# Order of the second norm, its modulated tiles and the filler products ahead of the feed-forward stage

**Profiler page.** The page is one execution under the profiler, slowest core; times in us unless marked ns, Lnnn a source line. Parts: engine busy times, 40 slices in busy tenths (PEclk is TensorE's granted clock), DMA queues, the critical chain, the costliest instruction groups (busy, mean ns, idle before and its releaser), DMA issues.

```text
span 574.4 us, 6542 instructions; the slowest of 8 cores (570.0 to 574.4 us)
## 1 busy us (share of the span) xinstructions
PE 549.7 (96%) x2512; PEld 390.3 (68%) x2512; DVE 402.3 (70%) x616; ACT 216.5 (38%) x256; POOL 100.7 (18%) x75
## 2 busy tenths in 40 slices
PE   2989999999999999989999999999999899999996
PEld 1334676768888888849888755455568666888885
DVE  3286968656659999243699888841229997988984
ACT  5564614200000020043110144444457567677762
POOL 0042033422342535000000100073080000000000
PEclk9999999999999999999999999999999999999999
DMA  8996552120411320669883599998769999999920
GB/s 230 331 346 221 137 203 74 73 74 0 152 74 70 146 74 0 219 183 310 273 288 128 179 313 350 339 338 270 268 241 306 348 340 347 346 343 330 335 124 37
DMA packets 21265, 125.80 MB, mean 219 GB/s; under 512 B 2161, under 2 KB 4337, under 8 KB 7410
## 3 DMA queue, kind: packets, MB, share of 16 engines
q1 hardware_dynamic: 19504, 120.62, 61.1%
q10 hardware_dynamic: 1730, 4.76, 2.9%
HBM read 124.85 MB, written 0.52 MB: 218 GB/s over the span
## 4 chain that ended last, share of the span: by engine, by line
PE 85%; DVE 8%; DMA 3%; ACT 2%; issue 1%; POOL 0%; SPq 0%; DVEq 0%; ACTq 0%; POOLq 0%
PE ps L746 15%; PE ps L748 15%; PE ps L747 15%; PE ps L838 11%; PE ps L887 8%; DVE raw_lo L1755 3%; PE ps L613 3%; PE ps L635 2%; PE ps L929 2%; PE ps L643 2%; PE ps L955 2%; DMA xr<-in_xc 2%; PE ps L696 2%; PE ps L697 1%; PE ps L905 1%
## 5 line engine op out<-in xcount | busy, mean ns | idle before, releaser
L1755 DVE TENSOR_TENSOR raw_lo<-raw,raw_hi 128x2048 fp32r<-128x2048 f32 x41 | 93.7, 2291 | 9.2 <-ACT raw_hi L1115 8.0
L1115 ACT ACTIVATE raw_hi<-raw 128x2048 fp32r<-128x2048 f32 x41 | 78.5, 1914 | 16.6 <-PE ps L748 16.6
L838 PE MATMUL ps<-raw,ho 128*128 128x512 f32 x144 | 66.0, 601 | 1.9 <-DMA raw<-in_w 1.9
L746 PE MATMUL ps<-h_hi,whi 128*128 128x512 f32 x128 | 52.2, 407 | 1.3 <-DVE h_lo L1434 0.7
L838 PEld LDWEIGHTS ps<-raw,ho 128*128 128x128 f32 x144 | 26.1, 190 | 37.7 <-issue 33.3
L748 PE MATMUL ps<-h_hi,wlo 128*128 128x512 f32 x128 | 49.9, 390 | 0.0
L747 PE MATMUL ps<-h_lo,whi 128*128 128x512 f32 x128 | 49.8, 389 | 0.0
L887 PEld LDWEIGHTS ps<-ho,raw 128*128 128x128 f32 x384 | 47.1, 190 | 3.8 <-issue 3.8
L887 PE MATMUL ps<-ho,raw 128*128 128x130 f32 (+1 forms) x384 | 47.5, 282 | 0.0
L746 PE MATMUL ps<-whi,h_hi 128*128 128x512 f32 x112 | 43.7, 390 | 0.0
L748 PE MATMUL ps<-whi,h_lo 128*128 128x512 f32 x112 | 43.6, 389 | 0.0
(11 more groups left out here) (252 smaller groups left out, 1019.3 us busy)
## 6 DMA issues: line engine op xcount, KB each, us to landing
raw<-in_w SPq DMA_DIRECT2D x99, 1024.0 KB, 11.0
mod_w<-in_w SPq DMA_DIRECT2D x8, 1024.0 KB, 20.9
xr<-in_xc SPq DMA_DIRECT2D x8, 512.0 KB, 13.0
a_b<-in_bias ACTq DMA_DIRECT2D x8, 320.0 KB, 9.7
xr<-in_xc SPq DMA_DIRECT2D x1, 1024.0 KB, 12.3
modr<-in_gbias ACTq DMA_DIRECT2D x1, 1024.0 KB, 14.2
w_sb<-in_w SPq DMA_DIRECT2D x1, 768.0 KB, 10.5
ho<-in_xc SPq DMA_DIRECT2D x1, 632.0 KB, 14.6
```

The costliest lines, as they stand in the source:

```text
L746: mmul(o, a_hi, b_hi, start=start, stop=False)
L838: mm = mmul(o, x[:, k0 + k, :], place[:, k * width:(k + 1) * width], start=start and k == 0, stop=stop and k == n - 1)
L1115: return nc.scalar.activation(o, i, f, **kw)
L1755: tt(raw_lo[SLOT[WHERE[kind, i]]][:, :], place[:, :], hi_place(kind, i)[:, :].bitcast(F32), ALU.subtract).then_inc(s_lod, 1)
```

**Timings so far.**

| what | value |
|---|---|
| median of 3 runs | 575.68 us (575.37 to 601.53) |
| profiled execution, its own time | 576.19 us |
| its span (slowest of 8 cores) | 574.4 us |
| spans of the 8 cores | 570.0 to 574.4 us |
| granted TensorE clock, mean of each core | 0.998 to 1.0 |
| busy: TensorE, VectorE, ScalarE | 549.7, 402.3, 216.5 us |
| last matmul of the output projection starts | 466.15 us |
| ScalarE's second sum of squares starts, lasts | 468.57, 0.19 us |

**Reference program.**

```python
x = x + g1 * x_mix                      # x_mix = merged @ w_o
h = modulate(rmsnorm(x, g_norm2[l]), sh2, sc2)
a, up = jnp.split(h @ w_ffn_in[l], 2, axis=-1)
x = x + g2 * ((jax.nn.silu(a) * up) @ w_ffn_out[l])
# D_MODEL 1024, D_FF 2816, 1024 tokens, float32
```

**Modification.** Four things. VectorE makes the low part of chunk fi 1 after the first four tiles' h2_lo instead of ahead of the mean, and that of fi 2 after the second four's instead of ahead of the first. The turned tiles go to three banks of PSUM with three signals instead of two banks and two signals; tiles 2 and 3 get scale and shift on VectorE, the other six on ScalarE. ScalarE makes the high part of fi 3 after its tiles instead of ahead of them. The products of constants go from 6 to 4 calls ahead of the turns and from 2 to 1 behind them (a call is two matmuls in the trace), into another bank.

```diff
--- before.py
+++ after.py
@@ -1060,15 +1060,14 @@
                     mm.then_inc(s_used, 1)
 
 
-            keep_running(7, 6)
+            keep_running(2, 4)
             pe.wait_ge(s_x1n, 1)
-            for half in range(2):
-                for k in range(4):
-                    c = 4 * half + k
-                    mm = turn(bank((6, 3)[half])[:, k * P:(k + 1) * P], x1n[:, c * P:(c + 1) * P])
-                mm.then_inc(s_h2tr, 1)
-
-            keep_running(7, 2)
+            for c in range(KT):
+                mm = turn(bank(H2_BANK[c])[:, c % 4 * P:(c % 4 + 1) * P], x1n[:, c * P:(c + 1) * P])
+                if c in (1, 3, 7):
+                    mm.then_inc(s_h2tr, 1)
+
+            keep_running(2, 1)
 
             def hidden(i, kh):
                 if kh == 0 and i >= 2:
@@ -1323,11 +1322,11 @@
                 func(mrg[:, t], x1[:, t], ACT.Square, accum_out=rs[:, 3 * half:3 * half + 1]).then_inc(s_ss2, 1)
             act.wait_ge(s_v2, 2)
             func(rs[:, 2:3], rs[:, 1:2], ACT.Abs_reciprocal_sqrt).then_inc(s_r2, 1)
+            for k in (0, 1, 4, 5, 6, 7):
+                act.wait_ge(s_h2tr, 3 if k >= 4 else 1)
+                func(h2T[:, k, :], bank(H2_BANK[k])[:, k % 4 * P:(k % 4 + 1) * P], ACT.Identity,
+                     scale=aff2[:, k:k + 1], bias=sh2[:, k:k + 1]).then_inc(s_h2, 1)
             chunk_hi("fi", 3)
-            for k in range(KT):
-                act.wait_ge(s_h2tr, k // 4 + 1)
-                func(h2T[:, k, :], bank((6, 3)[k // 4])[:, k % 4 * P:(k % 4 + 1) * P], ACT.Identity,
-                     scale=aff2[:, k:k + 1], bias=sh2[:, k:k + 1]).then_inc(s_h2, 1)
 
             def hidden_turned(i):
                 act.wait_ge(s_gtr, i + 1)
@@ -1798,7 +1797,8 @@
                 dve.wait_ge(s_used, rank(WHERE["wo", 2 * half + 1], read_by_pe))
                 own.done(tt(ytmp[:, t], bank(4 + half), modr[:, half, :], ALU.mult))
                 tt(x1[:, t], ytmp[:, t], xo_t[:, t], ALU.add).then_inc(s_x1, 1)
-                chunk_lo("fi", half)
+                if half == 0:
+                    chunk_lo("fi", 0)
             dve.wait_ge(s_ss2, 1)
             mean_eps(rs[:, 1:2], rs[:, 0:1], D).then_inc(s_v2, 1)
             dve.wait_ge(s_v2, 1)
@@ -1810,12 +1810,17 @@
             own.done(refine(rs[:, 2:3], rs[:, 1:2], rs[:, 0:1]))
             dve.wait_ge(s_x1, 2)
             ts(x1n[:, :], x1[:, :], rs[:, 2:3], None, ALU.mult).then_inc(s_x1n, 1)
-            chunk_lo("fi", 2)
+            dve.wait_ge(s_h2tr, 2)
+            for k in (2, 3):
+                own.mark(ts(h2T[:, k, :], bank(H2_BANK[k])[:, k * P:(k + 1) * P], aff2[:, k:k + 1], sh2[:, k:k + 1], ALU.mult,
+                            ALU.add))
+            own.wait()
             for half in range(2):
                 k = slice(4 * half, 4 * half + 4)
-                dve.wait_ge(s_h2, 4 * half + 4)
+                dve.wait_ge(s_h2, 4 * half + 2)
                 own.done(nc.vector.tensor_copy(h2_hi[:, k, :], h2T[:, k, :]))
                 tt(h2_lo[:, k, :], h2T[:, k, :], h2_hi[:, k, :].bitcast(F32), ALU.subtract).then_inc(s_h2lo, 1)
+                chunk_lo("fi", 1 + half)
 
 
             def turned_lo(i):
@@ -1847,6 +1852,7 @@
 
 
 
+H2_BANK = (6, 6, 7, 7, 3, 3, 3, 3)
 KD_BANK = (0, 2, 4, 2, 6, 6, 6, 6, 6)
 
 KV_BANK = (0, 1, 2, 3, 4, 6, 7)
```

**Predicted.** VectorE's list sets the gap before the feed-forward stage, then TensorE is the bound. First matmul 2.2 us earlier, but gT_lo only 1.1 (3.24 less 2.1): 575.68 - 1.1 = 574.6 us, range 573.3 to 575.9.

**Effect.** Run time stayed within half a per cent, down by 0.33%.

| | before | changed |
|---|---|---|
| median of 13 runs | 575.68 us | 573.96 us |
| ratio of undisturbed runs, 95% interval | 1 | 0.9967 [0.9956, 0.9978] |
| span of the profiled execution, slowest core | 574.4 us | 572.8 us |
| last matmul of the output projection to the end, median of 8 cores | 108.22 us | 106.74 us |

The kernel became 0.33% faster. The last row of the table is a sharper measure than the total: counted from the last matmul of the output projection, each of the eight cores needs 108.16 to 108.30 us before and 106.66 to 106.85 changed.

A forecast was written before the change was run, and what follows sets the result against it.

The forecast's parts named there:

- x1n and the turns about 1.5 us earlier, first feed-forward matmul 2.2: Gap after the output projection: without fi 1's low part (2.29 us) ahead of the mean, first feed-forward matmul starts near 473.3.
- Not all of it stays, since gT_lo closes VectorE's list: VectorE's list up to fo 0: low parts only move, TensorE still waits for gT_lo; net gain 1.1 us.
- 3.24 less 2.1 leaves gT_lo near 486.0, 1.1 us earlier.: VectorE ahead of gT_lo: 3.24 us of waiting goes; new tiles (about 0.6) and waits for squares and turns (about 1.5) come.
- The wait of 0.6 us foreseen ahead of the second chunk's matmuls: Second chunk's matmuls: fi 1 and the second h2_lo stand ahead of them, a wait of about 0.6 us.
- No fall of the clock, since the gaps stay under 1 us: TensorE around the turns: fewer constant products leave gaps under 1 us, so no fall from clock 1.00 was expected.
- this way to the other side: First chunks: thinner filler lowers the clock, some 20 us at half speed add 10 us, about 585; over 2% slower, chance 0.01.

**Why the prediction was right, and one term of it too small.**

The prediction said 574.6 us, 1.1 us faster; measured were 573.96 us, ratio 0.9967 [0.9956, 0.9978], so 1.3 to 2.5 us faster. On every core of the profiled executions the stretch from the last matmul of the output projection to the end shrank from 108.2 to 106.7 us, by 1.48.

**The main cause.** The gap of TensorE between output projection and feed-forward stage was as long as VectorE's list of work there, and the change takes two low parts of weight chunks (2.29 and 2.28 us) out of the front of that list and lets them run beside TensorE's matmuls. With VectorE's old order put back, at the old number of constant products and in an execution at full clock, the stretch took 108.83 us against 107.58 with the new order: the order is worth 1.25 us in that setting. The other parts carry no gain by themselves: with the shared tiles, the third bank and ScalarE's later high part alone the stretch took 0.61 us longer than before (108.83 against 108.22), and with the smaller number of products alone 108.24 on the core that kept its clock. They let the order's gain through. With the old number of products put back in the changed kernel 0.84 us of the gain is lost, with all tiles on ScalarE 0.60.

**x1n and the turns about 1.5 us earlier, first feed-forward matmul 2.2: right.** Counted from the last matmul of the output projection, TensorE's turns of the normalized x (x1n) start at 4.52 us instead of 5.97, the first feed-forward matmul at 7.19 instead of 9.41.

**Not all of it stays, since gT_lo closes VectorE's list: right in mechanism.** The first product of the second feed-forward matrix (fo 0) waits for gT_lo, the low part of the turned gated product, which VectorE makes after all the low parts that were only moved. It waited 0.75 us (0.54 before), and of the 2.2 us 1.48 was left. With gT_lo put one low part further forward in VectorE's list that wait was gone and the stretch took 105.70 us, 1.04 less than the changed kernel.

**The term that was mis-sized.** "3.24 less 2.1 leaves gT_lo near 486.0, 1.1 us earlier." gT_lo came 1.48 us earlier, counted from the last matmul of the output projection. In the sum 3.24 us is what VectorE waited ahead of the gated product before and no longer waits, and 2.1 what the new list adds: two tiles (0.6) and the waits for squares and turns (1.5). The added work was sized well: the tiles took 0.73 us, the two waits 0.60 and 0.75, together 2.08. The 3.24 was too small as the whole of what falls away. The old list had two more waits; in VectorE's timeline of the kernel before, core 1:

```profile
470.73 0.16 DVE L1370 SCALAR_TENSOR_TENSOR rs<-rs 128x1 f32<-128x1 f32 x1 [0.27 <-ACT rs L1115]
...
475.74 0.43 DVE L1817 CAST h_hi<-h2T 128x512 fp32r<-128x512 f32 x1 [0.24 <-ACT h2T L1115]
```

The first stays (0.27 for the root in both lists), the second, for the second four tiles, is gone. So 3.24 + 0.24 - 2.08 = 1.40 us; the last 0.08 is in no wait and lies between instructions. The wait of 0.6 us foreseen ahead of the second chunk's matmuls was 0.25, which changes nothing in this sum.

**No fall of the clock, since the gaps stay under 1 us: the clock held in this stretch, but the reason given is not a safe one.** The changed kernel has idle stretches of 0.69, 0.71 and 0.25 us there and a clock of 1.00 on all eight cores. Yet on core 5 of the same execution, at the start of the output projection, the clock fell to its lower level of 1.2 GHz (0.50) at about 454 us behind idle stretches of 0.90 and 0.79 us with four turns after each. The condition also mattered more than the prediction said. The number of constant products cut in the kernel before, with nothing else changed, leaves 2.14 and 1.50 us idle. There on seven of eight cores, all at 1.00 ahead of the gap, the granted clock fell in it or soon after, and six of them were then at 0.81 to the end; all six executions had cores at a lower clock, against 8 of 23 of the kernel before, and the ratio was 1.021 [1.020, 1.023]. The prediction priced this way to the other side at 10 us, as half speed for 20 us. Where the clock only went to 0.50 for some 7 us and came back to 1.00 the stretch took 2.0 us longer; where it went on to 0.81, 12.6 to 14.6 us (120.8 to 122.8 instead of 108.2). In the changed kernel the new order brings x1n 1.5 us forward and so closes the very gap that the missing products would have opened; with the old order in the changed kernel the gap is back at 2.14 us, all five executions had cores at a lower clock, and the ratio is 1.025.

The Trainium skill, "TensorE: Matmul & The Clock Gate", section "What's actually happening", states that the throttled clock is the default and that activity releases it; the trace with the products cut alone agrees in the fall (on one core a mean of 0.78 and 0.66 in the two stretches of 3 us that hold the end of 2.14 us of idleness and what follows it), while another core with the same idleness kept 1.00. The Trainium skill, "PSUM — Partial Sum Buffer", section "Engine vs sequencer instructions", states that matmuls start and complete in program order; the trace agrees: with the old number of products VectorE made x1n at the same point as in the changed kernel (it starts 3.7 us after the last matmul of the output projection in both), and the turns still stood behind all 12 matmuls of constants, at 5.38 instead of 4.52.

Open: what sends a core to 0.81 was not found. Three of the six cores that ended there had not been at 0.50, and the three others had been back at 1.00 for some 7 us or more. With gT_lo moved forward two cores went to 0.81 near 463 us, in dense matmuls ahead of the gap. Neither VectorE's new order alone in the kernel before nor ScalarE's later high part alone was run.

**What to carry to other kernels.**

When a serial chain between two dense stages runs through an engine that also prepares operands, put each preparation just ahead of its consumer and follow that engine's list until it next holds up TensorE: the early start is only kept as far as that point. Constant products that keep TensorE running have two prices, delay of real work where they outlast the chain and, more often, a fallen clock where they end too early, so their number must follow every change of the chain's length. When you sum up what a new order gives, count every wait of the old list that falls away, the small ones too.

**What the runs showed of the hardware.**

Cutting the constant products from 16 matmuls to 10 made this kernel 2.1% slower, though on the core that kept its clock they were off the path (108.24 us against 108.22). A lull of 2.14 us, eight turns, two matmuls and 1.50 us more went with a lower granted clock on seven of eight cores of the profiled execution: four fell to 0.50 inside this sequence, three went from 1.00 to 0.81 some 5 to 9 us behind it. The eighth kept 1.00 with the same lull, so such a lull makes a fall likely, not certain. At 0.81 50 us held 197 matmuls, at 1.00 228.

How often some cores had a mean clock below 0.98 went with the idle stretches of TensorE around the turns, in one series of executions: 2 of 12 with no idle stretch ahead of the first feed-forward matmul (changed kernel, old number of products), 8 of 23 with 0.43 and 0.62 us (kernel before), 9 of 12 with 0.70 and 1.27 (all tiles on ScalarE), 6 of 6 with 2.14 and 1.50 (products cut alone) and 5 of 5 with the old order in the changed kernel. In two other series the same idle stretches of 0.70 and 0.71 us went with 2 of 13 (changed kernel) and with 6 of 8 (gT_lo moved forward, where the kernel before had 4 of 9), so the lull is not the only thing that counts.
